# Mixture-of-experts decoder on one core: the token rows of experts 1 to 7 come from a scratch buffer in HBM instead of one-hot products

## What was changed

After routing is known, GpSimd writes each of the 256 token rows twice, once for each chosen expert, into `x_dram`, a buffer of 17 blocks of 128 rows in HBM; the row numbers `row_u` are those by which results were already taken back. Before each later expert it reads the next block of 128 rows into `next_rows`, which lies where the first half of `h_rows` was, and TensorE turns it by eight transposes of 128x128. The batch of expert 0 is still made by one-hot products. Rows of the buffer that no token fills must hold finite numbers, so GpSimd zeroes all of it during layer 0's dense SwiGLU, from a zeroed strip of `work`, and VectorE waits for that before `work` is used again in layer 1. VectorE no longer makes `pick` for later experts.

```diff
+        next_rows = h_rows[:, 0, :]
...
+            def turn_rows(half, o):
+
+                for m in range(4):
+                    d = 4 * half + m
+                    ins = pe.transpose(o[:, m * CAP:(m + 1) * CAP], next_rows[:, d * P:(d + 1) * P], ident)
+                return ins
...
-                        pe.wait_ge(pick_ready, i + 2)
+                        pe.wait_ge(x_taken, i * 16 + 16)
                         for half in range(2):
-                            ends(gather(half, reopen(f"te{half}")), f"te{half}")
+                            ends(turn_rows(half, reopen(f"te{half}")), f"te{half}")
...
+                        if l and s == units(l)[0]:
+                            dve.wait_ge(scratch_zeroed, 32)
...
-            for p in range(1, PASSES):
-                cols = slice(p * N_EXPERTS, (p + 1) * N_EXPERTS)
-                V.tensor_copy(rv[:, 0, :, cols], rv[:, 0, :, first])
-                step(V.tensor_scalar(rv[:, 1, :, cols], rv[:, 1, :, first], -float(p * CAP), None, ALU.add))
-
-            def pick_tokens(cols, done):
-
-                V.tensor_copy(cur[:, :, :], cols).then_inc(dve_step, 1)
-                dve.wait_ge(dve_step, done)
-                for t in range(2):
-                    ins = V.tensor_scalar(pick[:, t, :], const("iota"), cur[:, 1, t:t + 1], cur[:, 0, t:t + 1],
-                                          ALU.is_equal, ALU.mult)
-                ins.then_inc(pick_ready, 1)
...
-                    if (kind, s, q) == ("gate", EXP_STEPS - 1, 0):
-                        pick_tokens(rv[:, 0:2, :, bass.ds(i + 1, 1)].squeeze(3), i + (steps_before + 1))
...
+                if l == 0:
+
+                    full(pool, ("mix", 0, KT - 1))
+                    G.memset(work[:, 0:WIDE], 0.0).then_inc(scratch_zero, 1)
+                    pool.wait_ge(scratch_zero, 1)
+                    blank = work[:, 0:WIDE].unsqueeze(1).to_broadcast([P, ROUNDS + 1, WIDE])
+                    for half in range(2):
+                        rows = x_dram[:, half * WIDE:(half + 1) * WIDE].rearrange("(r p) d -> p r d", p=P)
+                        pool.dma_start(rows, blank).then_inc(scratch_zeroed, 16)
...
+            def scatter_rows():
+                pool.wait_ge(rows_known, 1)
+                for i in range(4):
+                    drained(pool, ("ht", i))
+                for j in (0, 2, 1, 3):
+                    pool.indirect_dma_start(x_dram[:, :], bass.IndirectOffsetOnAxis(ap=row_u[:, j:j + 1], axis=0),
+                                            h_rows[:, j % 2, :], None).then_inc(x_scattered, 16)
+                pool.wait_ge(x_scattered, 64)
+
+            def take_next(i):
+
+                for half in range(2):
+                    b, n = expert_job(f"te{half}", i, before=EXPERT_USES[EXPERT_JOB[f"te{half}"][0]])
+                    pool.wait_ge(bank_full[b], n)
+                pool.dma_start(next_rows, x_dram[bass.ds((i + 1) * CAP, CAP), :]).then_inc(x_taken, 16)
+
+            scatter_rows()
+            for half in range(2):
+                full(pool, ("te", half))
+            pool.dma_start(next_rows, x_dram[CAP:2 * CAP, :]).then_inc(x_taken, 16)
             store_y(0)
             with pool.Fori(1, N_EXPERTS) as e:
+                take_next(e)
                 store_y(e)
```

More of the change, by code:

```diff
@@ L360, in build @@
 def build(nc, x, meta_tokens, bias_table, onehot, mask_row, consts, params, w_in, w_out, w_gate, w_up, w_down,
-          e_gate, e_up, e_down, out, dist_dram, y_dram):
+          e_gate, e_up, e_down, out, dist_dram, y_dram, x_dram):
     bank_of, bank_uses = plan_banks()
@@ L555, in build @@
         y_copied = sem("y_copied")
+        scratch_zero = sem("scratch_zero")
+        scratch_zeroed = sem("scratch_zeroed")
+        x_scattered = sem("x_scattered")
+        x_taken = sem("x_taken")
         y_stored = sem("y_stored")
@@ L1795, in _ @@
             V.tensor_copy(row_u[:, :], row_of[:, :]).then_inc(rows_known, 1)
-            for p in range(1, PASSES):
-                cols = slice(p * N_EXPERTS, (p + 1) * N_EXPERTS)
-                V.tensor_copy(rv[:, 0, :, cols], rv[:, 0, :, first])
-                step(V.tensor_scalar(rv[:, 1, :, cols], rv[:, 1, :, first], -float(p * CAP), None, ALU.add))
-            def pick_tokens(cols, done):
-                V.tensor_copy(cur[:, :, :], cols).then_inc(dve_step, 1)
-                dve.wait_ge(dve_step, done)
-                for t in range(2):
-                    ins = V.tensor_scalar(pick[:, t, :], const("iota"), cur[:, 1, t:t + 1], cur[:, 0, t:t + 1],
-                                          ALU.is_equal, ALU.mult)
-                ins.then_inc(pick_ready, 1)
-            steps_before = dve_steps[0]
             def expert(i, first_unit):
@@ L1962, in _ @@
                 with pool.Fori(N_EXPERTS, ROUNDS) as i:
+                    take_next(i)
                     store_y(i)
@@ L2048 @@
     y_dram = nc.dram_tensor("y_scratch", (ROUNDS * CAP, D), F32, kind="Internal").ap()
-    build(nc, *args, out, dist_dram, y_dram)
+    x_dram = nc.dram_tensor("x_scratch", ((ROUNDS + 1) * CAP, D), F32, kind="Internal").ap()
+    build(nc, *args, out, dist_dram, y_dram, x_dram)
     r = run_bass_kernel_spmd(nc, [arrays], core_ids=[0])
```

## What the kernel has to compute

```python
def moe_swiglu(h, w_router, w_gate, w_up, w_down):
    B, L, D = h.shape
    t = h.reshape(-1, D)
    logits = (t @ w_router).astype(jnp.float32)
    top_v, top_i = lax.top_k(logits, TOP_K)                  # TOP_K = 2 of 8
    gates = jax.nn.softmax(top_v, axis=-1)
    combine = jnp.sum(jax.nn.one_hot(top_i, N_EXPERTS, dtype=jnp.float32) * gates[..., None], axis=1)
    out = jnp.zeros_like(t)
    for e in range(N_EXPERTS):
        ye = swiglu(t, w_gate[e], w_up[e], w_down[e])        # (silu(t @ wg) * (t @ wu)) @ wd
        out = out + combine[:, e:e + 1].astype(t.dtype) * ye
    return out.reshape(B, L, D)
```

## The kernel as it stood

| what | value |
|---|---|
| time, median of 3 runs (lowest to highest) | 1565.35 us (1564.52 to 1566.3) |
| the profiled execution: its own time, its span | 1564.12 us, 1562.4 us |
| busy share of the span: PE, PEld, DVE, ACT, POOL | 95%, 82%, 76%, 65%, 4% |
| chain that ended last, by engine | PE 87%, DVE 6%, issue 3%, ACT 2%, DMA 1% |
| HBM read, written | 416.41 MB, 5.26 MB |
| mean rate over the span; highest of 40 slices | 270 GB/s; 383 GB/s |
| rate in slices 7 to 10 (dense SwiGLU of layer 0) | 167, 185, 174, 160 GB/s |
| a 1 MB expert weight transfer, issue to landing | 6.7 to 7.0 us |
| y store, 512 KB, x8: GpSimd busy for one, to landing | 0.533 us, 6.7 us |

### Its profile

The page is one execution under the profiler, slowest core; times in us unless marked ns, Lnnn a source line. Parts: engine busy times, 40 slices in busy tenths (PEclk is TensorE's granted clock), DMA queues, the critical chain, the costliest instruction groups (busy, mean ns, idle before and its releaser), DMA issues.

```text
span 1562.4 us, 23535 instructions
## 1 busy us (share of the span) xinstructions
PE 1483.8 (95%) x8124; PEld 1277.8 (82%) x8124; DVE 1194.7 (76%) x1517; ACT 1009.9 (65%) x1339; POOL 63.8 (4%) x81
## 2 busy tenths in 40 slices
PE   6998899999898899999999999999999999999994
PEld 5987799999887778888888888888888888887883
DVE  5756455444767488989988989889988988898984
ACT  4345344433445367877777777878778778877782
POOL 0150000000122000000000000000000000000001
PEclk9998999999998999999999999999999999999997
DMA  9520255545321499999999999999999999999942
GB/s 310 170 63 1 81 167 185 174 160 179 109 82 55 154 352 373 365 344 372 370 339 377 371 332 381 370 330 381 375 333 383 358 367 354 364 377 336 367 163 95
DMA packets 209321, 422.56 MB, mean 270 GB/s; under 512 B 6688, under 2 KB 63192, under 8 KB 209256
## 3 DMA queue, kind: packets, MB, share of 16 engines
q1 hardware_dynamic: 206544, 412.18, 74.6%
q0 software_dynamic: 2160, 7.98, 1.4%
q10 hardware_dynamic: 552, 1.53, 0.3%
HBM read 416.41 MB, written 5.26 MB: 270 GB/s over the span
## 4 chain that ended last, share of the span: by engine, by line
PE 87%; DVE 6%; issue 3%; ACT 2%; DMA 1%; POOLq 0%; DVEq 0%; POOL 0%; SPq 0%; ACTq 0%
PE bank L1144 13%; PE bank L1142 13%; PE bank L1143 13%; PE bank L1169 6%; PE bank L1171 6%; PE bank L1170 6%; PE bank L755 5%; PE bank L754 5%; PE bank L753 5%; PE bank L1102 2%; PE bank L1154 1%; PE bank L900 1%; PE bank L976 1%; PE bank L979 1%; PE bank L978 1%
## 5 line engine op out<-in xcount | busy, mean ns | idle before, releaser
L1729 DVE TENSOR_TENSOR w_lo<-ring,w_hi 128x1024 fp32r<-128x1024 f32 x672 | 797.5, 1222 | 115.1 <-ACT w_hi L1407 102.5
L1407 ACT CAST w_hi<-ring 128x1024 fp32r<-128x1024 f32 x672 | 699.5, 1053 | 194.1 <-PE bank L1171 99.5
L1142 PE MATMUL bank<-w_hi,te_hi 128*128 128x512 f32 x896 | 353.4, 394 | 1.7 <-DVE arena L1776 1.7
L1144 PE MATMUL bank<-w_hi,te_lo 128*128 128x512 f32 x896 | 349.9, 391 | 0.0
L1143 PE MATMUL bank<-w_lo,te_hi 128*128 128x512 f32 x896 | 349.0, 390 | 0.0
L1500 DVE TENSOR_TENSOR t_lo<-ring,t_hi 128x1024 fp32r<-128x1024 f32 (+1 forms) x103 | 121.8, 1202 | 106.5 <-ACT t_hi L1235 106.4
L1144 PEld LDWEIGHTS bank<-w_hi,te_lo 128*128 128x128 f32 x896 | 168.2, 188 | 35.8
L1142 PEld LDWEIGHTS bank<-w_hi,te_hi 128*128 128x128 f32 x896 | 168.3, 188 | 35.6 <-issue 1.8
L1143 PEld LDWEIGHTS bank<-w_lo,te_hi 128*128 128x128 f32 x896 | 168.4, 188 | 34.2
L1169 PE MATMUL bank<-w_hi,hid_hi 128*128 128x512 f32 x448 | 179.2, 400 | 2.3 <-DVE hid_lo L1841 2.3
L1171 PE MATMUL bank<-w_hi,hid_lo 128*128 128x512 f32 x448 | 176.8, 395 | 0.0
(11 more groups left out here) (222 smaller groups left out, 1830.0 us busy)
## 6 DMA issues: line engine op xcount, KB each, us to landing
ring<-in_w_exp_gate SPq DMA_DIRECT2D x112, 1024.0 KB, 6.7
ring<-in_w_exp_up SPq DMA_DIRECT2D x112, 1024.0 KB, 7.0
ring<-in_w_exp_down SPq DMA_DIRECT2D x112, 1024.0 KB, 6.8
ring<-in_w_in SPq DMA_DIRECT2D x14, 1024.0 KB, 8.8
ring<-in_w_ffn_gate SPq DMA_DIRECT2D x11, 1024.0 KB, 5.3
ring<-in_w_ffn_up SPq DMA_DIRECT2D x11, 1024.0 KB, 5.3
ring<-in_w_out SPq DMA_DIRECT2D x8, 1024.0 KB, 5.9
ring<-in_w_ffn_down SPq DMA_DIRECT2D x8, 1024.0 KB, 5.2
```

Of the source, the lines that this page charges most:

```text
L1142: pe.matmul(o[:, :], te_hi[:, k, :], hi[:, cols], start=k == 0, stop=False)
L1144: ins = pe.matmul(o[:, :], te_lo[:, k, :], hi[:, cols], start=False, stop=k == KT - 1)
L1407: nc.scalar.copy(w_hi[:, n % SLOTS, :], unit_weights(n)).then_inc(unit_rounded, 1)
L1729: V.tensor_tensor(w_lo[:, n % SLOTS, :], unit_weights(n), w_hi[:, n % SLOTS, :].bitcast(F32), ALU.subtract).then_inc(unit_split, 1)
```

## A guess before measuring

The prediction took TensorE to bound the expert stage. From 1565.35 us it subtracted 21.5 us for the swap in eight experts and added 1 us for zeroing, giving about 1544.8 us, range 1541 to 1552.

## Timing with the edit

New time over old: 0.9863, so faster.

The changed kernel takes 1543.86 us (median of 4 runs, 1542.9 to 1544.41) against 1565.05 us of the kernel before (4 runs, 1564.52 to 1566.3). The ratio is 0.9863, with a 95% interval of 0.9851 to 0.9874: 21.2 us faster. The profiled execution took 1542.9 us, with a span of 1541.3 us.

The account below looks back on a forecast made before the run.

Parts of the forecast that it names:

- TensorE bounds the expert stage: Expert stage: TensorE busy 119.71 of 120 us, so an instruction taken out saves its time, if VectorE, ScalarE and weights keep up.
- Eight transposes cost 0.88 us: Gather of the next batch: 0.88 us replaces 3.57 us, saving 2.69 us in each of eight experts, 21.5 us.
- VectorE does not take the gain back: Behind the gather: VectorE's 2.95 us wait for ScalarE's rounding shrinks by 2.69 us, still leaving 0.26 us.
- No longer making the one-hot matrices helps VectorE: Expert stage: VectorE no longer makes the one-hot matrices, named beside its remaining 0.26 us wait; no size of its own.
- The first block has an expert's time to be scattered and read: Start of the expert stage: 110 us for scattering and reading the first block, as long for later blocks; off the path.
- The zeroing is hidden; 1 us was allowed: Layer 0's dense part: zeroing writes 8.9 MB while 160 to 185 of 383 GB/s are drawn; 1 us allowed.
- The rival, a DMA ceiling at 364 GB/s: Expert stage: DMA share 1.01 is the ceiling, gain lost, about 1580 us; chance 0.05 for slower by over 0.2%.
- The rival's own sum: Scratch traffic under the DMA ceiling: 5.2 MB of scattered and reread rows at 0.364 add 14 us.

## Review

### Why the prediction was right, and where its reasoning was not exact

The main cause is the number of TensorE instructions on the chain that ended last. The one-hot products that built an expert's batch were 32 instructions in 3.57 us, and eight transposes take 0.87 us. This stretch stood whole on the chain in all eight experts: 8 x 2.70 = 21.6 us, and the kernel became 21.2 us faster (1565.05 to 1543.86 us). With the one-hot products and their matrices put back, and everything else of the change kept, the kernel took 1565.67 us, the time of before.

Point by point:

- **TensorE bounds the expert stage, so its instructions count in full.** Right. It was busy 119.7 of 120 us before and 119.4 after, and the period of an expert fell from 123.28 to 120.59 us, by just what the swap saves.
- **Eight transposes cost 0.88 us, read from four transposes of the same form in 0.44 us.** Measured 0.87 us. Each transpose takes 0.109 us of the chain and each of the 32 instructions of the products 0.112 us, so one instruction became hardly cheaper. There are fewer of them: one for each of the eight tiles, where the products need two token tiles for each and show as two instructions for each float32 product (8 x 2 x 2 = 32). The Trainium skill, "Perfetto Trace Analysis", section "Transposes", asks to use the transpose, and not a standard matmul, where a transpose is meant, since it skips arithmetic. The transposes are the cheaper way in this trace too (0.87 against 3.57 us), but what was saved is the number of instructions: one transpose takes 0.109 us where one instruction of a product takes 0.112.
- **VectorE does not take the gain back: its wait of 2.95 us behind the swap shrinks by 2.69 to 0.26 us.** Measured 0.24 us. TensorE's own wait for the second part of the split batch, `te_lo`, stayed at 0.28 us. With six of the eight transposes taken out as well, VectorE's wait was 0, TensorE's wait grew to 0.60 us, and the kernel took 1541.93 us, a gain of 1.9 us (2.8 us by the period of an expert in the traces) where 5.2 us of instructions had gone. So this check was the one that mattered: another 0.65 us off TensorE in each expert was half lost.
- **No longer making the one-hot matrices helps VectorE.** It saves VectorE 0.85 us of work in each expert, but no time of the kernel. With VectorE making them as before, and nothing else put back, the kernel took 1543.12 us: they fit into short gaps between VectorE's units a little earlier, and the waits for ScalarE of 0.24 us and of 1.1 us stayed as they were.
- **The first block has an expert's time to be scattered and read.** Right. Its read was issued at 574 us, the transposes that need it start at 663.8 us, and TensorE stood idle before none of the 64 transposes.
- **The zeroing is hidden; 1 us was allowed.** Right in the result, imprecise in the reason. The prediction took the spare rate from slices of 39 us of the dense part, 160 to 185 of 383 GB/s. The 8.9 MB in fact went out all at once, within some 28 us from 186 us on, at the start of the dense part. There the rate rose from 111 to 384 GB/s, and the four weight transfers issued in that time landed after 13.9 to 15.6 us (medians) instead of 5.3. TensorE had enough weights ahead all the same: it was busy 20.00 of 20 us both with and without it. The 1 us was not needed: the kernel after is 0.33 us behind the kernel before just ahead of the zeroing and 0.36 us just ahead of the experts, and without any of the scratch traffic it took 1543.54 us. This unused term is about the whole distance between the forecast of 1544.8 us and the 1543.86 us measured.
- **The rival, a DMA ceiling at 364 GB/s, with 1580 us.** It did not come. The kernel after moves 375 GB/s in the expert stage and 380 in its first 120 us. There the scatter took its share first: from 555 to 575 us the weight queue moved 5.05 MB, without the scratch traffic 6.65 MB. Then the ring of weight slots caught up, with 25.2 MB against 23.6 from 575 to 640 us, and the weights landed after 9 to 12 us instead of 5.4 to 7.4. ScalarE waited for no weights even then. The rival's own sum was too small: it counted 5.2 MB of scattered and reread rows and 14 us, but four scatters of 128 rows of 4 KB and eight reads of 0.52 MB make 6.3 MB, at 364 GB/s 17 us. The Trainium skill, "DMA: Bandwidth & Descriptors", section "Where 436 GB/s comes from", lets the HBM side bind transfers between HBM and SBUF at about 358 GB/s for each core, which it works out as half of what one HBM stack gives its two cores. This kernel runs on one core alone, and the traces show that figure to be no ceiling for it: 364 GB/s over 120 us before the change and 375 after. The sign against a ceiling was in the profile before: a transfer landed 6.7 us after issue and one was needed every 2.9 us (42 in an expert's 123.28 us), so fewer than three were under way, with 14 slots in the ring. Had the DMA engines been what the kernel waits for, the transfers under way would have filled the ring, and ScalarE would have waited for them; all its waits in the expert stage of the kernel before end with TensorE.

### What to carry to other kernels

When one engine fills the chain, count its instructions in the stretch and compare with the same form elsewhere in the same trace; then ask of each other engine how long it idles in that stretch, and take that idle time as the limit of what may be removed. A second one-line experiment that removes still more shows whether that limit is real: here the idle time read 0.24 us and the room was some 0.33 us. A DMA share near 1 need not be a ceiling, and was none here: look at the time from issue to landing against the interval between issues, and at the highest slice.

### What was not expected of the hardware

The DMA share of a stretch hardly told how much more the DMA engines could do: it was 1.01 at 364 GB/s, 1.02 at 375 and 1.02 at 380, and 1.02 at 384 in the zeroing. And two large instructions of VectorE, one right after the other, overlap in the records: four of 1.22 us take 4.63 us and not 4.88. So a wait between two of them that reads 0.24 us is some 0.33 us of room (from the start at 907.05 to that at 908.51 us are 1.46 us, and 1.13 between starts without a wait). The period of an expert with two transposes instead of eight agrees: 120.24 us against 120.59, by the chain's `te_lo` at 910.53 and 1030.77 us. So the expectation of 8 x 0.24 = 1.9 us for that kernel was too small by the traces.
